# Expert weights read from HBM in 16 KB runs, with the features permuted to match

**Trace summary.** One profiled execution on the slowest core, in us unless ns is written; L12 is line 12 of the kernel. 1 busy time (PEld: TensorE's weight loads), 2 busy tenths in 40 slices (PEclk: granted clock), 3 DMA queues, 4 the chain that ended last, 5 costly groups with the idle time before them and its releaser, 6 DMA issues.

```text
span 1300.5 us, 16194 instructions
## 1 busy us (share of the span) xinstructions
PE 1228.8 (94%) x6685; PEld 615.0 (47%) x6685; DVE 280.0 (22%) x562; ACT 293.0 (23%) x625; POOL 94.3 (7%) x152
## 2 busy tenths in 40 slices
PE   7999979999999999999979879799999999999996
PEld 6978544343334333433358855434333433343332
DVE  3586350001000100010054472301000100010001
ACT  3563232111111111111054372311111111111111
POOL 1020221000000000000010011200000000000000
PEclk9999889999999999999989989899999999999999
DMA  9436637999999999999996505599999999999995
GB/s 346 154 130 232 270 145 292 409 409 409 410 410 410 410 409 410 410 409 409 409 387 264 194 1 188 201 401 409 409 410 409 410 410 410 410 409 409 410 409 220
DMA packets 123807, 444.15 MB, mean 342 GB/s; under 512 B 8250, under 2 KB 8436, under 8 KB 123764
## 3 DMA queue, kind: packets, MB, share of 16 engines
q1 hardware_dynamic: 123764, 443.53, 86.7%
HBM read 442.47 MB, written 1.05 MB: 341 GB/s over the span
## 4 chain that ended last, share of the span: by engine, by line
PE 86%; DVE 4%; DMA 4%; ACT 3%; SPq 1%; issue 1%; ACTq 0%; POOL 0%; POOLq 0%; DVEq 0%; PEldq 0%
PE PS L770 31%; PE PS L789 17%; PE PS L605 10%; PE PS L799 9%; PE PS L746 7%; PE PS L550 4%; DMA ring<-in_expert_w_gu_dram 4%; SPq L375 1%; PE PS L638 1%; PE PS L778 1%; PE PS L696 1%; ACT WK L1137 1%; PE PS L780 1%; PE PS L705 1%; PE PS L564 1%
## 5 line engine op out<-in xcount | busy, mean ns | idle before, releaser
L770 PE MATMUL PS<-ring,WK 128*64 128x512 f32 x2048 | 451.2, 592 | 2.9 <-DMA ring<-in_expert_w_gu_dram 2.9
L770 PEld LDWEIGHTS PS<-ring,WK 128*64 128x64 f32 x2048 | 146.4, 137 | 295.8 <-issue 288.1
L789 PE MATMUL PS<-ring,WK 128*64 128x512 f32 x1024 | 233.8, 598 | 2.4 <-DVE WK L1470 2.4
L1466 DVE TENSOR_TENSOR WK<-WK,PS 128x256 f32<-128x256 f32 x64 | 27.0, 421 | 723.6 <-ACT WK L1143 723.6
L799 PE MATMUL PS<-XT,WK 64*128 64x512 f32 x512 | 127.2, 615 | 1.4 <-ACT XT L1147 1.4
L789 PEld LDWEIGHTS PS<-ring,WK 128*64 128x64 f32 x1024 | 68.6, 136 | 121.6 <-issue 116.6
L1143 ACT ACTIVATE WK<-PS 128x256 f32<-128x256 f32 x64 | 24.5, 383 | 403.2 <-PE PS L770 403.2
L1137 ACT ACTIVATE WK<-PS,gains 128x192 f32<-128x192 f32 x176 | 64.3, 416 | 210.3 <-PE PS L746 210.3
L468 POOL TENSOR_TENSOR WK<-WK 128x192 f32<-128x192 bf16 x88 | 41.8, 507 | 751.9 <-PE PS L780 735.2
L746 PE MATMUL PS<-WK,XN 128*128 128x192 bf16 x704 | 87.6, 247 | 0.0
L799 PEld LDWEIGHTS PS<-XT,WK 64*128 64x128 f32 x512 | 44.1, 186 | 83.6 <-issue 80.5
(11 more groups left out here) (222 smaller groups left out, 880.1 us busy)
## 6 DMA issues: line engine op xcount, KB each, us to landing
ring<-in_expert_w_gu_dram SPq DMA_DIRECT2D x128, 2048.0 KB, 23.5
ring<-in_expert_w_down_dram SPq DMA_DIRECT2D x64, 2048.0 KB, 23.3
ring<-in_a_w_in_dram SPq DMA_DIRECT2D x8, 2048.0 KB, 15.0
ring<-in_w_kv_dram SPq DMA_DIRECT2D x4, 2048.0 KB, 21.7
ring<-in_a_w_out_dram SPq DMA_DIRECT2D x2, 2048.0 KB, 7.8
ring<-in_b_w_q_dram SPq DMA_DIRECT2D x2, 2048.0 KB, 21.0
ring<-in_b_w_out_dram SPq DMA_DIRECT2D x2, 2048.0 KB, 17.4
H<-in_x_dram SPq DMA_DIRECT2D x2, 512.0 KB, 3.8
```

The source lines that it names most:

```text
L770: last = mm(PS[CAP * half:CAP * (half + 1), B_GU, :].rearrange("p (a f) -> p a f", a=2), xe(k), cw[:, :, half, :], start=(k == 0), stop=(k ...
L789: last = mm(PS[CAP * nh:CAP * (nh + 1), B_Y, :], HG[:, j * P + half * CAP:j * P + (half + 1) * CAP], w[:, c, nh * 512:(nh + 1) * 512], sta ...
```

**Old kernel.**

| | us |
|---|---|
| time, median of three | 1307.3 |
| span of the profiled execution | 1300.5 |
| TensorE busy | 1228.8 (94%) |
| gate and up matmuls (L770), busy | 451.2 |
| down matmuls (L789), busy | 233.8 |
| combine matmuls (L799), busy | 127.2 |
| gather matmuls (L746), busy | 87.6 and 58.8 |
| DMA | 443.5 MB, mean 342 GB/s |

**Computes.**

```python
D_MODEL, SEQ, DEPTH, N_EXPERTS, D_EXPERT = 1024, 256, 2, 32, 512

def hier_moe(h, wg, bg, we, be, w_gu, w_down):   # w_gu (32, 1024, 1024), w_down (32, 512, 1024)
    t = h.reshape(-1, D)
    ...                                          # gates: top-1 group of 4, then top-2 of its 8 experts
    def expert(acc, inp):
        wgu, wd, g = inp
        a, u = jnp.split(t @ wgu, 2, axis=-1)
        y = (jax.nn.silu(a) * u) @ wd
        return acc + g[:, None].astype(y.dtype) * y, None
    out, _ = lax.scan(expert, jnp.zeros_like(t), (w_gu, w_down, gates.T))

def reference(...):
    for layer in range(DEPTH):
        h = h + (hgrn2_mixer(...) if layer == 0 else diff_attention(...))
        h = h + hier_moe(rmsnorm(h, ffn_norm_g[layer]), ...)
    return rmsnorm(h, final_norm_g)
```

**Patch.** Partition p now holds four successive rows of an expert's matrix in each slot instead of four rows that lie 128 apart. So the 16 KB of a partition are one run in HBM instead of four runs of 4 KB. Which feature stands at which partition changes with that: the gather takes every fourth feature as a stationary column (a step of 8 bytes in bf16), the gain by feature comes from a small table of its own, loaded in the new order by two more DMAs, and the gate and up matmuls read every fourth column of the weights (a step of 16 bytes in float32), so that the hidden features come out in the order in which the down weights lie. The arithmetic and the number of matmuls stay the same.

```diff
+        ffn_gain = sb("ffn_gain", [P, 2, KC])
...
-        gu_v = [expert_w_gu[l].rearrange("e (k p) n -> p e k n", p=P) for l in range(2)]
-        dn_v = [expert_w_down[l].rearrange("e (c p) n -> p e c n", p=P) for l in range(2)]
+        gu_v = [expert_w_gu[l].rearrange("e (i p k) n -> p e i (k n)", i=2, p=P) for l in range(2)]
+        dn_v = [expert_w_down[l].rearrange("e (p c) n -> p e (c n)", p=P) for l in range(2)]
+
+        def unit_source(l, e, i):
+            return gu_v[l][:, bass.ds(e, 1), i, :] if i < 2 else dn_v[l][:, bass.ds(e, 1), :]
...
+            for l in range(2):
+                sp.dma_start(ffn_gain[:, l, :].rearrange("p (i k) -> p i k", i=2),
+                             ffn_norm_g[l].rearrange("(i p k) -> p i k", i=2, p=P)).then_inc(lam_landed, 16)
...
-                sp.dma_start(ring[:, s, :].rearrange("p (e k n) -> p e k n", e=1, k=4), src).then_inc(landed[s], 16)
+                sp.dma_start(ring[:, s, :].rearrange("p (e n) -> p e n", e=1), unit_source(l, e, i)).then_inc(landed[s], 16)
...
+            def rows_of(part, t, k):
+                return XB[part][:, t, :].rearrange("q (i p k) -> q i k p", i=2, k=4)[:, k // 4, k % 4, :]
...
-                        last = mm(PS[:, bank, j * width:(j + 1) * width], XB[part][:, t, k * P:(k + 1) * P], pd[:, t],
+                        last = mm(PS[:, bank, j * width:(j + 1) * width], rows_of(part, t, k), pd[:, t],
...
-                        cw = w[:, kk, :].rearrange("p (a h f) -> p a h f", a=2, h=2)
+                        cw = w[:, kk, :].rearrange("p (a f h j) -> p a h j f", a=2, h=2, j=2)
                         for half in range(2):
-                            last = mm(PS[CAP * half:CAP * (half + 1), B_GU, :].rearrange("p (a f) -> p a f", a=2), xe(k),
-                                      cw[:, :, half, :], start=(k == 0), stop=(k == KC - 1), tile_position=(0, CAP * half))
+                            last = mm(PS[CAP * half:CAP * (half + 1), B_GU, :].rearrange("p (a j f) -> p a j f", a=2, j=2), xe(k),
+                                      cw[:, :, half, :, :], start=(k == 0), stop=(k == KC - 1), tile_position=(0, CAP * half))
...
-                                  scale=gains[:, GA_F + 8 * l + k:GA_F + 8 * l + k + 1])
+                                  scale=ffn_gain[:, l, k:k + 1])
...
-            dve.wait_ge(lam_landed, 16 * 9)
+            dve.wait_ge(lam_landed, 16 * 11)
```

More of the change, by code:

```diff
@@ L404, in expert_layer @@
                                 sp.wait_ge(xs.combined, r * NE + e + 1)
-                                src = gu_v[l][:, bass.ds(e, 1), 4 * i:4 * i + 4, :] if i < 2 else dn_v[l][:, bass.ds(e, 1), :, :]
-                                sp.dma_start(ring[:, i, :].rearrange("p (e k n) -> p e k n", e=1, k=4),
-                                             src).then_inc(more_landed[l], 16)
+                                sp.dma_start(ring[:, i, :].rearrange("p (e n) -> p e n", e=1),
+                                             unit_source(l, e, i)).then_inc(more_landed[l], 16)
                     sp.wait_ge(xs.combined, (ROUNDS - 1) * NE + 1)
@@ L1518, in expert_layer @@
                                 last = vs(XE[0][:, k, 0:CAP], PS[:, B_XG, k * CAP:(k + 1) * CAP],
-                                          gains[:, GA_F + 8 * l + k:GA_F + 8 * l + k + 1], None, ALU.mult)
+                                          ffn_gain[:, l, k:k + 1], None, ALU.mult)
                             last.then_inc(xs.gather_taken, 1)
```

**Outcome.** Run time went up by 36.4%.

The changed kernel took 1781.47 us (median, 1779.79 to 1783.27) against 1306.71 us before (the median of four runs here): a ratio of 1.3643, with a 95% interval of 1.3616 to 1.3670. It is 474.8 us slower. Its profiled execution has a span of 1779.2 us.

What follows compares the result with a forecast made beforehand. The prediction took TensorE to bound most of the experts' stretch. With 5.5 us of the 10.6 us of weight waits regained and no cost expected from strided reads, it forecast 1302 us, range 1291 to 1318 us.

Steps and rivals of the forecast that it cites:

- TensorE sets the end in the experts' stretch: Experts' stretch: TensorE busy 198.05 of 200 us, idle for weights only 10.6 us, so anything added to a matmul counts in full.
- Longer runs make the transfers faster, by an estimated 7%: Weight transfers: per engine about 16 ns fixed plus 75 ns per 2 KB, so 612 ns for 16 KB, some 7% faster.
- The shorter waits bring back 5.5 us: Gate and up matmuls: of 10.6 us waiting for weights, 5.5 us come back, some 2.8 us in the first layer.
- The gather's stationary reads in steps of 8 bytes stay hidden behind its matmuls: Gather: weight loads of 98 ns, 61.3 us for 704, stay hidden beside 87.6 us of matmuls despite 8-byte steps.
- The float32 moving reads in steps of 16 bytes keep their pace: Float32 reads in 16-byte steps: no slowdown expected, since a float32 column takes several cycles.
- The strongest way to end slower: Gather: 1,056 strided loads standing out by 40 ns each, 42 us, giving 1344 us; slower by over 0.5% had chance 0.23.

**Why the prediction was wrong.**

The measured main cause is this: in the changed kernel the gate and up matmuls read every fourth float32 column of the weights from SBUF, a step of 16 bytes, and a moving column then takes 1.76 ns instead of 0.84 ns. These matmuls went from 451.2 to 932.5 us, and TensorE, busy for 99% of the experts' stretch, passed nearly all of it on: 474.8 us slower. With these reads alone put back to neighbouring columns the kernel took 1301.4 us; with these reads alone strided in the kernel before it took 1781.2 us.

Step by step:

- **TensorE sets the end in the experts' stretch, so what a matmul gains or loses counts in full.** Right. The spans of the two profiled executions differ by 478.7 us: 481.3 us more in these matmuls, less 2.9 us in which they had waited for weights. The medians differ by 474.8 us, as the four runs of the kernel before spread over 4.9 us.
- **Longer runs make the transfers faster, by an estimated 7%.** Right. With the reads put back to neighbouring columns the transfers ran at 428 GB/s and a share of 1.01, against 409 GB/s and 1.03 before. At a full share, as the estimate reckons, that is 424 against 397 GB/s, 6.7% more (the estimate's own terms, 660 ns against 612 ns for 16 KB, make 7.8%). The bytes that arrive rose by 4.6%. The Trainium skill ("DMA: Bandwidth & Descriptors", section "Where 436 GB/s comes from") puts the ceiling of the SBUF ports at 435.2 GB/s; the trace agrees, with 428 GB/s, 1.7% below it.
- **The shorter waits bring back 5.5 us.** Right in kind, too large: with all of the change but the strided reads the gain was 2.9 us (0.7 to 5.0 us). The prediction put all of TensorE's extra idle time from 600 to 660 us down to weights. In the trace of the kernel before, the last experts of the first layer show three waits there:

```profile
647.76 3.65 PE L770 MATMUL PS<-ring,WK 128*64 128x512 f32 x16 [1.46 <-DMA ring<-in_expert_w_gu_dram]
...
654.53 3.65 PE L789 MATMUL PS<-ring,WK 128*64 128x512 f32 x16 [0.61 <-DVE WK L1470]
...
658.86 1.99 PE L799 MATMUL PS<-XT,WK 64*128 64x512 f32 x8 [0.68 <-ACT XT L1147]
```

  Only the first is for weights, and it is gone with the reads put back; the 0.61 us for VectorE and the 0.68 us for ScalarE stay. With 1.43 us at the end of the second layer the waits for weights come to 2.9 us, the size of the gain. The changed kernel has them no more either, and there the transfers even had time to spare: they moved 285 GB/s at a share of 0.78 from 400 to 600 us.
- **The gather's stationary reads in steps of 8 bytes stay hidden behind its matmuls.** Right. The loads grew from 98 to 115 ns, and the gather's matmuls from 87.6 to 88.5 us for 704 of them and from 58.8 to 60.0 us for the other 352. That is within what executions differ by: with neighbouring stationary columns, in the run with steps of 8 bytes in the gate and up reads, they took 89.7 and 60.0 us.
- **The float32 moving reads in steps of 16 bytes keep their pace, "since a float32 column takes several cycles".** This is the step that failed. The term stood in the sum with 0 us and measured 481.3 us. The slack was there, but too small: a float32 instruction takes a column in 0.84 ns, 2.0 cycles at the granted 2.4 GHz, while with 16 bytes between columns each takes 1.76 ns, 4.2 cycles. With steps of 8 bytes the time was 1320.4 us, with steps of 32 bytes 1803.7 us. That fits a cost for each line of 16 bytes opened, and not one for the distance, apart from the last 2%.
- **The strongest way to end slower** was seen in strided reads, but put on the wrong operand: on the gather's weight loads, at 42 us. The prediction gave the reads that carry 451 us of matmuls one clause and no price. Nothing in the trace of before could price them, because no large matmul there has a strided moving operand; that is a reason to give them a wider range, and none to set them to zero.

The Trainium skill ("SBUF — State Buffer", section "Specifications (TRN2)") says that SBUF has lines of 16 bytes and that at least two accesses in a line are needed for full bandwidth. The runs agree in the main: with two columns of each line in a row (8 bytes) the matmuls took 472.2 us against 451.2 us, with one (16 bytes) 932.3 us. "Full" is not quite met at 8 bytes, where 4.7% are lost. The Trainium skill, in the section "Door 1: The DMA port swizzle (why `[64,N]` ≈ `[32,N]`)" of "SBUF — State Buffer", counts a stride of 4 float32 as free; here the measurement differs and decides, as just that stride doubled the matmuls' time.

**What to carry to other kernels.**

When a layout is changed for the sake of the DMA engines, price what it does to the moving operand of the largest group of matmuls first: multiply the columns by the lines of 16 bytes that each has to open (1.76 ns a line here, against 0.84 ns for a float32 column and instruction), and let at least two reads in a row fall into the same 16 bytes. A faster transfer is worth no more than the waits that end in it: here 4.6% more bandwidth on 403 MB of weights came with a gain of 2.9 us, because the matmuls waited for weights in two places only. And a slow read doesn't show as a wait in the profile: it shows as a longer matmul, and as "issue" in front of the weight loads behind it.

**What the runs showed that I had not expected.**

- The limit of strided moving reads belongs to a single stream: with 768 of the 2,048 instructions left out, those of one column half, an expert's gate and up matmuls took 14.39 us, as with both halves (14.40 us).
- Between steps of 16 and of 32 bytes, in a pattern of shorter inner runs, there are another 18 ns for each pair of instructions (932.3 to 950.7 us). Whether the step or the shorter runs bring them wasn't tried.
- Issuing a 2 MB transfer kept SyncE's queue for a median of 4.3 us with 4 KB runs and for 0.33 us with 16 KB runs, at a similar load of the DMA engines (409 and 428 GB/s). With 4 KB runs and a lighter load (285 GB/s, the kernel before with steps of 16 bytes) it was 0.37 us, so the run length alone doesn't make an issue slow. SyncE's issue rows of the gate and up weights, with the durations in ns as least, median and most; first the kernel before, then it with steps of 16 bytes, then the changed kernel with its reads put back:

```profile
L375 SPq DMA_DIRECT2D ring<-in_expert_w_gu_dram x128: 367/4318/6793, 110.2 to 1255.7; - x128
```

```profile
L375 SPq DMA_DIRECT2D ring<-in_expert_w_gu_dram x128: 367/373/5895, 110.6 to 1697.2; - x128
```

```profile
L378 SPq DMA_DIRECT2D ring<-in_expert_w_gu_dram x128: 327/333/504, 111.6 to 1241.5; - x128
```

The slow issues stand in the chain of waits of the kernel before, right ahead of the last transfer of each layer, the one that TensorE waited for; in the first layer:

```profile
615.24 3.71 SPq L375
...
618.99 5.07 SPq L375
...
624.46 23.25 DMA ring<-in_expert_w_gu_dram
```

So whether the 2.9 us came from the faster transfers or from their quicker issue isn't shown: the 16 KB runs changed both at once.
